# Width-4 short convolution of a gated DeltaNet projection: one tap moved from TensorE to VectorE, later steps shifted by one

### What is the reference?

```python
qkv, new_sc_buf = causal_depthwise_conv(p[..., O_QKV:O_Z], sc_buf, sc_w)   # SHORT_CONV = 4 taps, 1536 channels
qkv = jax.nn.silu(qkv).astype(jnp.float32)
q = l2_norm(qkv[..., :DN_QK].reshape(bsz, seq, DN_HEADS, DN_DK)) * (DN_DK ** -0.5)
k = l2_norm(qkv[..., DN_QK:2 * DN_QK].reshape(bsz, seq, DN_HEADS, DN_DK))
v = qkv[..., 2 * DN_QK:].reshape(bsz, seq, DN_HEADS, DN_DV)
```

### What was edited?

For the blocks of 512 tokens the diagonal matmuls are three instead of four. The fourth tap, that of the unshifted column, is a VectorE instruction (`dve_tap`) that multiplies `pre` by the tap's weight per channel, adds the PSUM bank that TensorE has just written and writes the bank; ScalarE's SiLU and the reuse of `pre` wait for it. Squares, sums and transposes of an item come one step later, and `pe_q2` stands ahead of the projection in TensorE's step. The blocks of 16 samples keep four matmuls.

```diff
@@ -1013,7 +1013,7 @@
 
     def pe_front(pe):
         pe.wait_ge(*on("dve_c", "idb"))
-        for k in range(K0, KQ + NQ + 2):
+        for k in range(K0, KQ + NQ + 3):
             s = k - KQ
             if 0 <= k <= NT:
                 norm_transpose(pe, k, rows(k))
@@ -1025,12 +1025,12 @@
                 pe_q0(pe, 0)
             if 0 <= k - 6 < 16:
                 pe_conv(pe, k - 6)
+            if 0 <= s - 3 < NQ:
+                pe_q2(pe, s - 3)
             if 1 <= s < NQ:
                 pe_q0(pe, s)
             if 0 <= s - 1 < NQ:
                 pe_q1(pe, s - 1)
-            if 0 <= s - 2 < NQ:
-                pe_q2(pe, s - 2)
             b, c = ln_unit(k, 7)
             if b is not None:
                 pe_var(pe, b, c)
@@ -1046,12 +1046,12 @@
                 norm_transpose(pe, JKV + s // 12, 128)
             if s in (16, 18):
                 pe_otl(pe, (s - 16) // 2)
-            if s == 41:
+            if s == 42:
                 pe_scalars3(pe)
                 pe_scalars2(pe)
 
     def act_front(act):
-        for k in range(K0, KQ + NQ + 2):
+        for k in range(K0, KQ + NQ + 3):
             s = k - KQ
             if 0 <= k <= NT and k % 2 == 0:
                 norm_evict_act(act, k, rows(k), k * 128, hT)
@@ -1069,12 +1069,12 @@
                 act_q0(act, s)
             if 0 <= s - 1 < NQ:
                 act_q1(act, s - 1)
-            if s == 42:
+            if s == 43:
                 act_scalars1(act)
             if s == 52:
                 act_decay(act, 0)
-            if 0 <= s - 2 < NQ:
-                act_q2(act, s - 2)
+            if 0 <= s - 3 < NQ:
+                act_q2(act, s - 3)
             b, c = ln_unit(k, 7)
             if b is not None and c == 3:
                 act_ln0(act, b)
@@ -1125,9 +1125,11 @@
             if 0 <= s < NQ:
                 dve_q0(dve, s)
             if 0 <= s - 1 < NQ:
-                dve_q1(dve, s - 1)
+                dve_tap(dve, s - 1)
             if 0 <= s - 2 < NQ:
-                dve_q2(dve, s - 2)
+                dve_q1(dve, s - 2)
+            if 0 <= s - 3 < NQ:
+                dve_q2(dve, s - 3)
             if b is not None and c == 3:
                 dve_ln0(dve, b)
             b, c = ln_unit(k, 12)
@@ -1144,9 +1146,9 @@
                 dve_scalars1(dve)
             if s == 15:
                 dve_scalars2(dve)
-            if s == 40:
+            if s == 41:
                 dve_scalars3(dve)
-            if s == 42:
+            if s == 43:
                 dve_scalars4(dve)
             if s in (3, 8):
                 norm_mean(dve, JKV + s // 8, 128)
@@ -1214,9 +1216,11 @@
             pe.wait_ge(*on("act_q", "x", i - 2))
         else:
             pe.wait_ge(*on("dve_u", "u", 18))
-        for j in range(4):
+        taps = 3 if bi < 4 else 4
+        for j in range(taps):
             rhs = pre[i % 2][:, j:j + 512] if bi < 4 else pres[:, ch, :, j]
-            ins = pe.e.matmul(ps[b][:, 0:n], lhsT=scd[ch % 2][:, j, :], rhs=rhs, start=(j == 0), stop=(j == 3))
+            ins = pe.e.matmul(ps[b][:, 0:n], lhsT=scd[ch % 2][:, j, :], rhs=rhs, start=(j == 0),
+                              stop=(j == taps - 1))
         ins.then_inc(*up("pe_q", "sc", i))
 
     def tok_on(i):
@@ -1256,7 +1260,7 @@
     def act_q1(act, i):
         grp, hh, ch, bi, t0, n = qi(i)
         b = 2 + i % 2
-        act.wait_ge(*on("pe_q", "sc", i))
+        act.wait_ge(*(on("dve_q", "tap", i) if bi < 4 else on("pe_q", "sc", i)))
         if bi == 4:
             dst = vTs[:, hh, :] if grp == 2 else sS[:, ch, :]
         elif grp == 2:
@@ -1302,7 +1306,7 @@
         if bi < 4:
             p = pre[i % 2]
             if i >= 2:
-                dve.wait_ge(*on("pe_q", "sc", i - 2))
+                dve.wait_ge(*(on("dve_q", "tap", i - 2) if qi(i - 2)[3] < 4 else on("pe_q", "sc", i - 2)))
                 dve.wait_ge(*on("dve_q", "halo", i - 1) if bi > 0 else on("dve_q", "pre", i - 2))
             if bi == 0:
                 dve.e.memset(p[:, 0:3], 0.0).then_inc(*up("dve_q", "halo", i))
@@ -1320,6 +1324,16 @@
         else:
             dve.wait_ge(*on("act_q", "psn", ch))
             dve.e.tensor_copy(out=pnew_s[:, ch, :], in_=ps[i % 2][:, 0:NS]).then_inc(*up("dve_q", "pre", i))
+
+    def dve_tap(dve, i):
+        grp, hh, ch, bi, t0, n = qi(i)
+        if bi == 4:
+            return
+        b = 2 + i % 2
+        dve.wait_ge(*on("pe_q", "sc", i))
+        dve.e.scalar_tensor_tensor(out=ps[b][:, :], in0=pre[i % 2][:, 3:515],
+                                   scalar=pc[:, PC_SCW + ch * 4 + 3:PC_SCW + ch * 4 + 4], in1=ps[b][:, :],
+                                   op0=ALU.mult, op1=ALU.add).then_inc(*up("dve_q", "tap", i))
 
     def dve_q1(dve, i):
         grp, hh, ch, bi, t0, n = qi(i)
```

### What does the profiler show before the change?

One profiled execution on the slowest core, in us unless ns is written; L12 is line 12 of the kernel. 1 busy time (PEld: TensorE's weight loads), 2 busy tenths in 40 slices (PEclk: granted clock), 3 DMA queues, 4 the chain that ended last, 5 costly groups with the idle time before them and its releaser, 6 DMA issues.

```text
span 1396.6 us, 26603 instructions; the slowest of 8 cores (1382.8 to 1396.6 us)
## 1 busy us (share of the span) xinstructions
PE 1226.3 (88%) x9590; PEld 676.0 (48%) x9590; DVE 669.7 (48%) x1671; ACT 513.4 (37%) x1058; POOL 166.5 (12%) x170
## 2 busy tenths in 40 slices
PE   1778877998968889989989579889999999999997
PEld 1333333454446667844446444345555445555443
DVE  3334455445536676446669756523332223333355
ACT  4445435334335666533458643321111001111222
POOL 1000020101035666310000000001001000000000
PEclk9999878999977887579999799999999999999999
DMA  9864560200163455356468977347835002952022
GB/s 229 164 138 98 110 104 16 34 2 10 27 121 89 93 107 119 72 121 176 101 157 212 224 203 238 123 98 119 133 73 84 0 1 44 156 108 33 27 110 108
DMA packets 120415, 145.99 MB, mean 105 GB/s; under 512 B 14606, under 2 KB 94750, under 8 KB 120255
## 3 DMA queue, kind: packets, MB, share of 16 engines
q1 hardware_dynamic: 69263, 109.67, 29.1%
q0 software_dynamic: 51024, 34.62, 18.5%
HBM read 160.87 MB, written 19.17 MB: 129 GB/s over the span
## 4 chain that ended last, share of the span: by engine, by line
PE 73%; DMA 9%; DVE 6%; issue 5%; ACT 4%; POOL 1%; SPq 0%; DVEq 0%; ACTq 0%; POOLq 0%
PE ps L406 40%; PE ps L2567 11%; PE ps L407 6%; DMA wsl_m<-w_in 3%; PE ps L1219 3%; DMA qb_qb<-q_d 2%; PE ps L839 1%; DMA u_d<-upad_bu 1%; PE ps L1771 1%; DMA Gb_d<-g_d 1%; PE ps L471 1%; PE ps L1480 1%; DVE Kt_at L2350 1%; PE ps L2418 1%; PE ps L1490 1%
## 5 line engine op out<-in xcount | busy, mean ns | idle before, releaser
L406 PE MATMUL ps<-hT_m,wsl_m 128*128 128x512 bf16 (+1 forms) x840 | 180.9, 356 | 7.5 <-DMA wsl_m<-w_in 7.5
L2549 ACT ACTIVATE sgf_f<-ps 128x416 f32<-128x416 f32 (+1 forms) x110 | 56.7, 515 | 330.5 <-PE ps L407 330.5
L2558 DVE TENSOR_TENSOR aT_f<-ps,sgf_f 128x416 bf16<-128x416 f32 (+1 forms) x110 | 64.7, 588 | 217.8 <-PE ps L407 217.8
L2567 PE MATMUL ps<-wdn_f,aT_f 128*128 128x512 bf16 (+1 forms) x748 | 162.2, 379 | 3.6 <-DVE aT_f L2558 2.1
L406 PE MATMUL ps<-hT_m,wg_f 128*128 128x416 bf16 (+1 forms) x770 | 153.6, 340 | 0.7 <-ACTq L415 0.7
L406 PE MATMUL ps<-hT_m,wu_f 128*128 128x416 bf16 (+1 forms) x770 | 153.6, 340 | 0.0
L2567 PEld LDWEIGHTS ps<-wdn_f,aT_f 128*128 128x128 bf16 (+1 forms) x748 | 71.7, 97 | 93.8 <-issue 9.0
L406 PEld LDWEIGHTS ps<-hT_m,wsl_m 128*128 128x128 bf16 x840 | 72.3, 101 | 84.7 <-issue 23.5
L406 PEld LDWEIGHTS ps<-hT_m,wg_f 128*128 128x128 bf16 x770 | 75.6, 98 | 60.8 <-issue 2.6
L406 PEld LDWEIGHTS ps<-hT_m,wu_f 128*128 128x128 bf16 x770 | 75.7, 98 | 59.9 <-issue 1.4
L2576 DVE TENSOR_TENSOR x_x<-ps,x_x 128x512 f32<-128x512 f32 (+1 forms) x68 | 46.8, 689 | 73.0 <-PE ps L2567 73.0
(11 more groups left out here) (359 smaller groups left out, 2176.6 us busy)
## 6 DMA issues: line engine op xcount, KB each, us to landing
Kt_at<-cmk SPq DMA_DIRECT2D x32, 512.0 KB, 5.8
Vt_as<-cmv SPq DMA_DIRECT2D x32, 512.0 KB, 5.7
Z_bu<-u_d SPq DMA_DIRECT2D x64, 135.0 KB, 3.2
xin_b<-x_p SPq DMA_DIRECT2D x16, 512.0 KB, 10.7
xr_xr<-x_p SPq DMA_DIRECT2D x16, 512.0 KB, 7.2
y_p<-x_x SPq DMA_DIRECT2D x16, 512.0 KB, 2.7
wdn_f<-w_down POOLq DMA_DIRECT2D x4, 1408.0 KB, 17.6
wg_f<-w_gate POOLq DMA_DIRECT2D x10, 512.0 KB, 7.6
```

The lines of the kernel that those rows point to most:

```text
L406: pe.e.matmul(out, lhsT=lhs(kc), rhs=rhs(kc), start=(kc == 0), stop=False)
L2549: act.e.activation(out=sgf[q % 3][:, 0:n], in_=ps[2 * (q % 3)][:, 0:n], func=AF.Silu).then_inc(*up("act_f", "sg", q))
L2558: dve.e.tensor_tensor(out=aT[:, f, t0:t0 + n], in0=ps[2 * (q % 3) + 1][:, 0:n], in1=sgf[q % 3][:, 0:n], op=ALU.mult).then_inc(*up("dve_f", ...
L2567: ins = pe.e.matmul(ps[6 + half][:n, :], lhsT=aT[:, k, t * 128:t * 128 + n], rhs=wdn[half][:, k, :], start=(k == 0), stop=(k == 10))
```

### How long did it take before?

| | us |
|---|---|
| time, median of 3 runs (lowest, highest) | 1400.86 (1394.83, 1406.17) |
| time of the profiled execution | 1398.45 |
| span of its slowest core (of all cores) | 1396.6 (1382.8 to 1396.6) |
| TensorE busy in the span | 1226.3 (88%) |
| VectorE busy | 669.7 (48%) |
| ScalarE busy | 513.4 (37%) |
| the tap matmuls `ps<-pre_q,scd_q`, 192 of 128x512 | 51.1 |

### Faster or slower?

New time over old: 1.032, so slower.

| | before | after |
|---|---|---|
| time, median of 4 runs each (lowest, highest), us | 1400.01 (1394.83, 1406.17) | 1442.82 (1441.39, 1447.01) |
| ratio, 95% interval | | 1.032 (1.028 to 1.036) |
| spans of the 8 cores, profiled execution, us | 1382.8 to 1396.6 | 1420.0 to 1439.5 |
| tap matmuls of 128x512 | 192 | 144 |
| VectorE busy, us | 669.7 | 698.7 |

The change costs 43 us. Some executions of any of these kernels have a lower clock on the cores of one die and take longer; ratios and medians here are of the others. In the profile's chain of work that ended last, VectorE's share of the span doubles while TensorE's falls. The first line is of the page before, the second of the page after.

What follows compares the result with a forecast made beforehand. The prediction took TensorE to bound the kernel through the k and v items; k +20, q +10 and v -3 summed to +27, giving 1428 us, 8 times in 10 between 1409 and 1446.

Steps and rivals of the forecast that it cites:

- The ring: In q and k items, cast, tap, square, sums, transposes and projection wait in turn: 4.3 us in place of 2.91, +1.4.
- a wait of the tap for the step's last matmuls: On VectorE, the tap waits for matmuls that TensorE does last in its step; no size of its own.
- The k groups: Four channel groups of k: three items pay +1.4 us, one about 0.9, some 5 us per group, +20 in all.
- The q groups: Channel groups of q beside the layer norm, where TensorE already waits: half the k cost taken, +10 us.
- The v groups: The v items have no squares and gain 0.2 us each, -3 us in all.
- The clock: In the k items, gaps may pull the clock down as in the q window; then the loss is more, no size given.

### Why the prediction came out right, and which terms were off

**The main cause.** Forecast were 1428 us, 27 more than before; measured were 1442.82, 43 more. The change put the sums of squares ahead of the projection on TensorE, while the square they need stands on VectorE behind cast and new tap, and the cast waits for the projection that TensorE has just done. So cast, tap, square, sums and the next projection follow one another in a ring. In a channel group of k TensorE idled four times for 1.18 to 1.35 us; in a middle item the round took 4.33 us in place of 2.91, and the group of five items 17.44 in place of 12.12. With only the sums' call moved behind the projection, and the tap kept, the time was 1.001 of the kernel before (0.997 to 1.005), against 1.032 for the change. That one position carries the loss.

**The ring, predicted at 4.3 us, measured 4.33.** The prediction built it from spacings of the old timeline: 0.48 to the cast, cast, tap, square, then 1.83 for sums and projection. The tap was put at the cast's 0.70 us and took 0.755 (median of 48). The formula also held elsewhere: without the tap in the ring it gives 3.5, and the runs showed 3.61 (changed kernel with the square ahead of the tap) and 3.62 (the new order with four matmuls and no tap on VectorE). The prediction also named a wait of the tap for the step's last matmuls; in the trace these were done 0.15 us before the cast ended, and its sum rightly went by the cast.

The Trainium skill (VectorE: DVE Perf Modes, Why PSUM operands drop a tier) says that an fp32 operand in PSUM holds a VectorE instruction at its basic rate. The trace agrees: the tap with its fp32 bank took 0.755 us and the cast from PSUM 0.694, the bf16 square in SBUF of the same size 0.42.

**The k groups, predicted +20 us, measured +25.0: right but for the clock.** The prediction took three full rings and a shorter one in each of four groups, some 5 us a group. With the clock at its full level a group took 5.3 us more, in the first two lines (one group before, the same one after on core 1; start and end, length, busy us of the engines, and third from the end the granted clock). On core 2 the lower clock fell into this group, and it took 2.1 us more again, in the last line:

```profile
284.37:296.49 12.12, 12.12 (x94) 6.24 (x92) 5.79 (x20) 4.74 (x10) 0.00 (x0) 1.00 0.00 0
```

```profile
290.13:307.56 17.43, 12.15 (x89) 6.03 (x88) 8.24 (x23) 4.74 (x10) 0.00 (x0) 1.00 0.00 1
```

```profile
294.41:313.92 19.51, 14.14 (x88) 6.71 (x89) 8.25 (x23) 4.74 (x10) 0.00 (x0) 0.85 0.00 1
```

Four groups of 17.44 us make 69.8, and the stage took 73.6 on core 2. An estimate from these figures: some 21 of the 25 us are the ring, and 3.5 to 4 the clock.

**The q groups, predicted +10, measured +16.0: a step that failed.** The prediction took half of the k cost, since TensorE already waited there. On core 2 the old wait for the layer norm's squares (L909) did shrink, but by 6.7 us only (10.8 to 4.1), while the waits in front of the sums of squares (L1239) grew from 2.9 to 17.5 us and those of the taps for the cast (L1222) from 3.7 to 6.2. Here the new waits came mostly on top of the old. After the change (in all, times, longest):

```profile
PE ps L1239 <- DVE sqb_q L1350: 15.1, 12, 3.1
PE ps L1222 <- DVE pre_q L1317: 6.2, 2, 5.6
PE ps L909 <- DVE csq_b L893: 4.1, 3, 2.6
PE ps L1239 <- DVE pre_q L1315: 2.4, 2, 1.3
```

The other part is the clock, granted at 0.76 in this stage of core 2 and 0.85 before. Over 96.2 and 79.5 us that is up to 23.1 and 11.9 us lost, so up to 11.2 more; it is a bound, as some of the slow stretches lie in waits. The cores of the one execution fall in two groups: four had 0.81 to 0.86 in this stage and took 89.0 to 90.8 us, four had 0.74 to 0.76 and took 96.1 to 96.9. So some 7 us go with the lower clock, and even the cores with the higher one lost 12 us or so against the 77.4 before.

**The v groups, predicted -3, measured +6.1: the other step that failed, in its sign.** The prediction said that v items have no squares and so only gain. But their transposes (L1250) moved ahead of the projection as well, and TensorE then waited for ScalarE and for VectorE's scaling of v (core 2; the last line is the last sums of k):

```profile
PE ps L1250 <- DVE vb_q L1289: 3.3, 1, 3.3
PE ps L1250 <- ACT pres_q L1257: 2.7, 2, 2.0
PE ps L1250 <- ACT vTs_m L1272: 2.4, 1, 2.4
PE ps L1239 <- DVE pre_q L1315: 1.2, 1, 1.2
```

These are 9.6 us where the waits before were 3.5. The clock has a part here too: the five cores at 0.94 took 55.1 us, the three at 0.97 took 51.8. With the sums and transposes behind the projection the v stage took 47.0 us, 2.0 less than before, so the saved matmul is real and this order hid it.

**What offset it.** From the first z SiLU on, the kernel ran 4.9 us shorter than before (1021.9 against 1026.8, medians of the cores). Nothing in the runs explains this; single cores of one kernel differ by more (1015.7 to 1028.2). The sum of the terms was +27; the three stages together lost 47 and the kernel 43. So the mechanism and the ring were right, two of the three terms were not, and the time of 1442.82 us lies 3 us inside the range of 1409 to 1446. That it lies inside owes something to luck, as the 4.9 us had no part in the prediction.

**The clock.** The prediction said that gaps might pull it down in the k items, and they did. On core 2 after, k stage (L1239 the sums, L406 the projection, and a window around them):

```profile
290.81 0.25 PE L1239 MATMUL ps<-oneb_m,sqb_q 128*128 128x1 bf16 x4 [1.34 <-DVE sqb_q L1350]
...
291.42 3.19 PE L406 MATMUL ps<-hT_m,wsl_m 128*128 128x512 bf16 x7
```

```profile
290.00:300.00 10.00, 7.95 (x36) 3.66 (x37) 2.43 (x10) 1.76 (x4) 0.00 (x0) 0.51 0.00 0
```

The seven matmuls take 3.19 us where they took 1.67, the granted clock of the window is 0.51, the lower level of 1.2 GHz. Before it TensorE had only the repeated gaps of 1.34 us. Over the stage the clock is 0.93, at most 5.1 us of its 73.6. The Trainium skill (TensorE: Matmul & The Clock Gate, A second HAM failure mode: psum-queue depth-cycling) says that short idle times between groups of matmuls, if frequent enough, make the clock swing between its two levels; the trace agrees. How much of the 43 us is the clock and how much the waits was not separated by a run: moving the sums took away both. The cores of the changed kernel, compared above, put some 4 us on the clock in k, 7 in q and 3 in v where it was lowest; these are estimates, and a core with more waits may be the one whose clock falls.

### What carries over to other kernels?

When work of an older item is moved to another place of a step in a software pipeline, follow it round: what it waits for on the other engine, what stands ahead of that in the other engine's queue, and what that in turn waits for here. If the answer is "what this engine did just before", the two queues are in lockstep whatever their busy shares say. Put a long independent piece, here eight projection matmuls, between the last producer and the first consumer; and check the short items of the loop, as the 16-column block here covered too little and left a wait of about 1.25 us in each group, more than the saved matmuls gave back.

Do not count on new waits vanishing in a stage that waits already: here 17 us of waits came and less than 7 of the old ones went. And compare stages between events that the change leaves in their place: counted from the first k eviction, which moved by a step, the k stage would seem to have lost 20.9 us and not 25.0.

### What was not expected of the hardware?

On core 2 of the changed kernel the clock fell in the k items with no gap of TensorE above 1.35 us in the 10 us before. With the new order and no tap on VectorE, the k items had gaps of 0.17 to 0.48 us and in each group one of 1.19, and the clock stayed at 1.00; with the square ahead of the tap, gaps of 0.63 to 1.20, it was 0.95; in the changed kernel, mostly 1.18 to 1.35, it was 0.93. And the tap, which reads and writes a PSUM bank that TensorE has just filled and ScalarE reads next, took 0.732 to 0.757 us in all 48 items of every core, so no item shows a delay by the other engines.
